# Keys, values and latents ahead of the core's own queries at the start of the projection

### What does this kernel compute?

```python
h = _rmsnorm(x, g_mix[l])
p = jnp.einsum('bsd,dc->bsc', h, w_in)
fq, fk, fv, f_logit, q_lat, kv_lat, k_rope_raw = jnp.split(p, IN_SPLITS, axis=-1)
...
cq = jnp.einsum('bsr,rc->bsc', _rmsnorm(q_lat, g_q), w_q_up)
ckv = jnp.einsum('bsr,rc->bsc', _rmsnorm(kv_lat, g_kv), w_kv_up)
```

### Which lines change?

Blocks 0 and 1 trade places in the loads, the splits and the matmuls. Block 1 now makes both halves of its values in the same pass over the chunks. Query weights have three slots instead of four, and the third is in the rotary key's buffer, whose rows of ones GpSimd now sets after the queries are done. The inverse root of block 1 stands among the splits of the last query weights; the sum of squares of block 0 is taken in block 2, after its first half of keys.

```diff
-        Q_SLOTS = 4
+        Q_SLOTS = 3
+        late_keys = keep["krs"][:, SEQ - 2 * W_Q:]
+        wq = [[t[:, 0, :], t[:, 1, :], late_keys[:, cols(part, W_Q)]] for part, t in enumerate(early_wq)]
...
+        TURN = [1, 0] + list(range(2, BLOCKS))
+        PLACE = {n: i for i, n in enumerate(TURN)}
-        NORMS = [("x", 0), ("x", 1), ("x", 2), ("lat", 1), ("q", 0), ("lat", 2)]
+        NORMS = [("x", 1), ("x", 0), ("x", 2), ("lat", 1), ("q", 0), ("lat", 2)]
...
-                    src, width = (io["w_q"][i], W_Q) if i < KC else (io["w_kv"][i - KC], W_KV)
+                    src, width = (io["w_kv"][i], W_KV) if i < KC else (io["w_q"][i - KC], W_Q)
...
+                    if n == 2:
+                        pool.wait_ge(q_chunk_done, KC)
+                        pool.wait_ge(summed, QTR * (n + 1))
+                        nc.gpsimd.memset(keep["krs"][3 * ROPE:P, :].bitcast(F32), 1.0).then_inc(krs_ones, 1)
...
 (ScalarE)
                 for i in range(2 * KC):
                     if i % 2 == 0:
-                        high(i // KC, i % KC // 2)
+                        high(TURN[i // KC], i % KC // 2)
                     high_weight(i)
+                    if i == KC + Q_SLOTS - 1:
+                        deviation(("x", 1))
+                    elif i == KC + Q_SLOTS + 1:
+                        latent_square(1)
                 for q in range(QTR):
                     high(2, q)
-                deviation(("x", 0))
-                deviation(("x", 1))
-                latent_square(1)
-                high_keys(1)
                 for t in range(2):
                     values(1, t)
+                high_keys(1)
+                deviation(("x", 0))
...
 (VectorE)
                     low_weight(i)
+                    if i == KC + Q_SLOTS - 1:
+                        variance(("x", 1))
+                    elif i == KC + Q_SLOTS:
+                        inverse(("x", 1), rstd[:, 1, :])
+                        by_token(1)
+                    elif i == KC + Q_SLOTS + 1:
+                        read_latent(1)
                 for q in range(QTR):
                     low(2, q)
-                variance(("x", 0))
-                variance(("x", 1))
-                inverse(("x", 1), rstd[:, 1, :])
-                by_token(1)
-                read_latent(1)
                 read_keys(1)
                 rotary_key(1)
+                low_values(1, 0)
+                low_values(1, 1)
+                variance(("x", 0))
                 inverse(("x", 0), rstd[:, 0, :])
                 read_queries()
-                low_values(1, 0)
...
 (TensorE: the chunks of block 1 first, with both v_part of each chunk, then sums(1) and those of block 0)
+                    for m in (2, 3, 4, 5, 0, 1):
+                        if c == 0 and m == 0:
+                            pe.wait_ge(var_done, ORDER["x", 1] + 1)
...
                         if n == 2 and b == 0:
+                            sums(0)
+                        elif n == 2:
                             sums(2)
                             latent_sums(1)
```

More of the change, by code:

```diff
@@ L113, in project @@
         gate_hi = flat[:, V_END:V_END + 2 * BT].bitcast(F32R).rearrange("p (b c) -> p b c", b=2)
-        Q_SLOTS = 4
+        Q_SLOTS = 3
         early_wq = [t[:, 0:2 * W_Q].rearrange("p (s c) -> p s c", s=2) for t in (keep["lat_hi"], keep["lat_lo"])]
-        wq = [[t[:, 0, :], t[:, 1, :], w[:, KC - 1, 0:W_Q], w[:, KC - 2, 0:W_Q]] for t, w in zip(early_wq, (w_hi, w_lo))]
+        late_keys = keep["krs"][:, SEQ - 2 * W_Q:]
+        wq = [[t[:, 0, :], t[:, 1, :], late_keys[:, cols(part, W_Q)]] for part, t in enumerate(early_wq)]
         square, lanes = sb("square", [P, 2, XC, BT]), sb("lanes", [P, XC, BT])
@@ L162, in project @@
         up_landed, up_high, up_ready = sem("up_landed"), sem("up_high"), sem("up_ready")
+        krs_ones = sem("krs_ones")
         rope_done, rope_in, rope_added = sem("rope_done"), sem("rope_in"), sem("rope_added")
@@ L187, in load_x @@
                 def load_x(n, q):
-                    if n > 0:
-                        sp.wait_ge(x_ready, QTR * (n - 1) + q + 1)
-                        sp.wait_ge(squared, QTR * (n - 1) + q + 1)
+                    i = PLACE[n]
+                    if i > 0:
+                        sp.wait_ge(x_ready, QTR * (i - 1) + q + 1)
+                        sp.wait_ge(squared, QTR * (i - 1) + q + 1)
                     src = io["x_own_t"] if n == 0 else io["x_t"][:, cols(n - 1, BT)]
@@ L219, in _ @@
                     if i % 2 == 0:
-                        load_x(i // KC, i % KC // 2)
+                        load_x(TURN[i // KC], i % KC // 2)
                     load_w(i)
-                    if i > KC:
-                        dst, src = consts[i - KC - 1]
+                    if 4 < i < 5 + len(consts):
+                        dst, src = consts[i - 5]
                         sp.dma_start(dst, src).then_inc(const_landed, 16)
@@ L293, in _ @@
                     add_squares(n)
+                    if n == 2:
+                        pool.wait_ge(q_chunk_done, KC)
+                        pool.wait_ge(summed, QTR * (n + 1))
+                        nc.gpsimd.memset(keep["krs"][3 * ROPE:P, :].bitcast(F32), 1.0).then_inc(krs_ones, 1)
+                        pool.wait_ge(krs_ones, 1)
                     if n >= 2:
@@ L315, in high @@
                 def high(n, q):
-                    act.wait_ge(x_landed[q], 16 * (n + 1))
+                    i = PLACE[n]
+                    act.wait_ge(x_landed[q], 16 * (i + 1))
                     if n == 2:
+                        act.wait_ge(v_done, 2)
+                    elif n == 3:
                         act.wait_ge(q_chunk_done, KC)
-                    elif n > 2:
+                    elif n > 3:
                         act.wait_ge(v_done, 2 * (n - 2))
-                    nc.scalar.activation(act_hi[:, n % 2, cols(q, XC), :], x_sb[:, q, :, :], ACT.Copy).then_inc(x_high, 1)
-                    if n > 0 or q >= 2:
-                        act.wait_ge(summed, QTR * n + 1 if q >= 2 else QTR * (n - 1) + 2 + q)
+                    nc.scalar.activation(act_hi[:, i % 2, cols(q, XC), :], x_sb[:, q, :, :], ACT.Copy).then_inc(x_high, 1)
+                    if i > 0 or q >= 2:
+                        act.wait_ge(summed, QTR * i + 1 if q >= 2 else QTR * (i - 1) + 2 + q)
                     nc.scalar.activation(square[:, q % 2], x_sb[:, q, :, :], ACT.Square).then_inc(squared, 1)
@@ L331, in high_weight @@
                         act.wait_ge(gains_landed, 16)
+                    c = i % KC
                     if i < KC:
-                        if i >= Q_SLOTS:
-                            act.wait_ge(q_chunk_done, i - Q_SLOTS + 1)
-                        dst, width = wq[0][i % Q_SLOTS], W_Q
-                    else:
[L338 to L342, removed]
+                        dst, width = w_hi[:, c, :], W_KV
+                    else:
+                        if c >= Q_SLOTS:
+                            act.wait_ge(q_chunk_done, c - Q_SLOTS + 1)
+                        dst, width = wq[0][c % Q_SLOTS], W_Q
                     nc.scalar.activation(dst, w_raw[:, i % RAW, 0:width], ACT.Identity, scale=gains[:, c:c + 1]
@@ L448, in _ @@
                 nc.vector.memset(ones[:, :], 1.0)
-                nc.vector.memset(carry[:, :], 0.0)
-                nc.vector.memset(keep["krs"][3 * ROPE:P, :].bitcast(F32), 1.0).then_inc(consts_set, 1)
+                nc.vector.memset(carry[:, :], 0.0).then_inc(consts_set, 1)
                 def low(n, q):
-                    dve.wait_ge(x_high, QTR * n + q + 1)
-                    hi = act_hi[:, n % 2, cols(q, XC), :].bitcast(F32)
-                    nc.vector.tensor_tensor(act_lo[:, n % 2, cols(q, XC), :], x_sb[:, q, :, :], hi, ALU.subtract
+                    i = PLACE[n]
+                    dve.wait_ge(x_high, QTR * i + q + 1)
+                    hi = act_hi[:, i % 2, cols(q, XC), :].bitcast(F32)
+                    nc.vector.tensor_tensor(act_lo[:, i % 2, cols(q, XC), :], x_sb[:, q, :, :], hi, ALU.subtract
                                             ).then_inc(x_ready, 1)
@@ L459, in low_weight @@
                     dve.wait_ge(w_high, i + 1)
+                    c = i % KC
                     if i < KC:
-                        hi, lo, width = wq[0][i % Q_SLOTS], wq[1][i % Q_SLOTS], W_Q
+                        hi, lo, width = w_hi[:, c, :], w_lo[:, c, :], W_KV
                     else:
-                        hi, lo, width = w_hi[:, i - KC, :], w_lo[:, i - KC, :], W_KV
-                    c = i % KC
+                        hi, lo, width = wq[0][c % Q_SLOTS], wq[1][c % Q_SLOTS], W_Q
                     nc.vector.scalar_tensor_tensor(lo, w_raw[:, i % RAW, 0:width], gains[:, c:c + 1], hi.bitcast(F32),
@@ L471, in variance @@
                     if kind == "x":
-                        dve.wait_ge(sums_done, n + 1)
```

(49 more changed lines are left out.)

### What does the profiler show before the change?

One profiled execution on the slowest core, in us unless ns is written; L12 is line 12 of the kernel. 1 busy time (PEld: TensorE's weight loads), 2 busy tenths in 40 slices (PEclk: granted clock), 3 DMA queues, 4 the chain that ended last, 5 costly groups with the idle time before them and its releaser, 6 DMA issues. The chain is left out here.

```text
span 756.2 us, 11542 instructions; the slowest of 8 cores (737.9 to 756.2 us)
## 1 busy us (share of the span) xinstructions
PE 699.4 (92%) x4430; PEld 619.0 (82%) x4430; DVE 552.4 (73%) x874; ACT 360.1 (48%) x582; POOL 183.4 (24%) x142
## 2 busy tenths in 40 slices
PE   5989999999999986999999887798999999999995
PEld 5978798998998974888888766576889999999884
DVE  5679899999998895677777597997666444445554
ACT  5663424364365545374455454551464444444443
POOL 1243102332241351242112396771000000000001
PEclk9999999999999995699999998997888888889998
DMA  7872322523424049255552300005536555555631
GB/s 201 249 217 67 112 89 84 172 89 111 145 102 161 36 141 216 68 133 149 146 137 57 137 4 0 1 2 188 174 111 200 164 168 166 167 167 169 194 112 55
DMA packets 54958, 95.67 MB, mean 127 GB/s; under 512 B 4500, under 2 KB 39140, under 8 KB 53732
## 3 DMA queue, kind: packets, MB, share of 16 engines
q1 hardware_dynamic: 54904, 94.94, 41.4%
HBM read 76.97 MB, written 17.98 MB: 126 GB/s over the span
## 5 line engine op out<-in xcount | busy, mean ns | idle before, releaser
L677 PE MATMUL psum<-k_work_hi,p_w_hi 128*128 128x256 f32 (+1 forms) x408 | 118.1, 289 | 1.1 <-DVE p_kr_b L523 0.6
L677 PE MATMUL psum<-k_work_hi,p_w_lo 128*128 128x256 f32 (+1 forms) x408 | 114.7, 281 | 0.0
L677 PE MATMUL psum<-k_work_lo,p_w_hi 128*128 128x256 f32 (+1 forms) x408 | 114.6, 281 | 0.0
L677 PEld LDWEIGHTS psum<-k_work_hi,p_w_hi 128*128 128x128 f32 (+1 forms) x408 | 74.2, 182 | 4.3 <-DVE p_w_lo L465 2.8
L677 PEld LDWEIGHTS psum<-k_work_lo,p_w_hi 128*128 128x128 f32 (+1 forms) x408 | 74.2, 182 | 0.5
L677 PEld LDWEIGHTS psum<-k_work_hi,p_w_lo 128*128 128x128 f32 (+1 forms) x408 | 74.2, 182 | 0.0
L1355 POOL TENSOR_TENSOR m_added_up<-m_added_up,k_work_raw 128x512 f32<-128x512 f32 (+5 forms) x48 | 56.8, 1196 | 21.9 <-ACT k_work_raw L1386 20.6
L1703 POOL TENSOR_TENSOR k_q_raw<-k_work_raw,c_last_gain 128x512 f32<-128x512 f32 x2 | 2.6, 1276 | 233.5 <-DVE k_work_raw L1786 233.5
L1425 DVE TENSOR_TENSOR k_work_lo<-k_work_raw,k_work_hi 128x512 fp32r<-128x512 f32 (+5 forms) x48 | 47.8, 1030 | 9.6 <-ACT k_work_raw L1386 9.1
L1107 DVE CUSTOM_DVE_ANT_0 f_scratch<-psum,f_max_masks 128x512 f32<-128x512 f32 x64 | 43.3, 689 | 14.8 <-PE psum L1191 11.0
L1025 ACT ACTIVATE k_work_hi<-psum 128x1024 fp32r<-128x1024 f32 (+3 forms) x32 | 22.4, 701 | 63.3 <-PE psum L1239 56.5
(11 more groups left out here) (294 smaller groups left out, 2279.9 us busy)
## 6 DMA issues: line engine op xcount, KB each, us to landing
k_w_raw<-w_ff SPq DMA_DIRECT2D x64, 512.0 KB, 4.5
k_work_raw<-x_t SPq DMA_DIRECT2D x32, 256.0 KB, 4.6
feat<-p_w_raw SPq DMA_DIRECT2D x32, 256.0 KB, 2.5
f_v<-v_dram SPq DMA_DIRECT2D x8, 1024.0 KB, 6.0
p_w_raw<-w_kv SPq DMA_DIRECT2D x8, 612.0 KB, 6.1
v_dram<-p_w_raw SPq DMA_DIRECT2D x8, 512.0 KB, 3.0
v_dram<-p_v_odd SPq DMA_DIRECT2D x8, 512.0 KB, 3.1
f_ka<-feat SPq DMA_DIRECT2D x8, 512.0 KB
```

The costliest lines, as they stand in the source:

```text
L677: op = nc.tensor.matmul(out, w[i], a[j], start=start and k == 0, stop=stop and k == 2, skip_group_check=shared)
```

### What were the times without the change?

| | us |
|---|---|
| median of 3 runs | 743.85 |
| lowest, highest | 742.7, 745.07 |
| span of the profiled execution, slowest core | 756.2 |
| TensorE (PE) busy in it | 699.4 |
| VectorE (DVE) busy in it | 552.4 |
| ScalarE (ACT) busy in it | 360.1 |
| GpSimd (POOL) busy in it | 183.4 |

### What was expected?

TensorE, almost unbroken but fed by VectorE, bounds the kernel: block 2 starts 3 us earlier, but the later sum delays VectorE's chain to 127 to 130 us, about 1 us net cost; 745.0 us, range 740.5 to 748.5.

### Faster or slower?

The edit cost 0.98% of the run time.

The changed kernel takes 752.4 us (median of 16 runs) against 744.66 us of the kernel before in the same runs: a ratio of 1.0098, 95% interval 1.0078 to 1.0119, so it is slower by about 7 us. Executions in which some cores ran at a clearly lower granted clock than the rest stay in the medians but are left out of the ratios, except one of 753.09 us with everything early (two cores at 0.929), without which that ratio would be 1.0016 and not 1.0032.

What follows compares the result with a forecast made beforehand.

Steps and rivals of the forecast that it cites:

- the pace passes to VectorE: From the second block of keys, reached by TensorE at 63.1 us in the kernel before, VectorE sets the pace.
- the sum stands 11.2 us into block 2: Queries' norm waits for this sum, at about 71.5 us; the inverse begins near 72.5 us instead of 68.1.
- a gain of 3 us turned into a loss of 1: Block 2 begins 3 us earlier, but VectorE's chain ends between 127 and 130 us: about 1 us net cost.
- The length of the chain: VectorE, inverse root to block 3's latents: 58.7 us; two value reads of about 0.7 us leave, contention may save 2.
- the start of block 2: TensorE reaches the second block of keys near 60 us, 3 us earlier than in the kernel before.
- The first matmul: TensorE's start: an estimated 10.9 us instead of 9.0, as the first phase's weights are larger.
- The first phase: TensorE's first matmuls: 30 units of 0.12 us per chunk, about 28 us for eight chunks.
- The query phase: Between first phase and block 2: queries add about 17 us, plus some 3 us of stalls around the first inverse root.

Runs made afterwards that it cites:

- everything early: Changed kernel with rotary tables and three quarters of block 2's activations loaded earlier, block 0's sum ahead of block 2's keys: 744.1 us, ratio 1.0032.
- the sum early: Changed kernel with block 0's sum ahead of block 2's keys and two low value reads ahead of the keys' read: 742.98 and 745.76 us, no ratio.
- the second run: Changed kernel with only block 0's sum ahead of block 2's keys, timed again: 745.35 us, too few executions for a ratio.

### Why was the prediction wrong?

Times in this part are medians of the eight cores of one profiled execution, where no core is named. As a landmark that all kernels share serves the moment at which TensorE sums the squared latents of block 3.

**The main cause.** The changed kernel is about 1% slower (1.0098) because VectorE's long chain through the queries starts later, and TensorE later waits for its end. That chain starts when TensorE has summed block 0's squares, which the change puts 11.4 us into block 2, and on core 0 it lasts 56 us to the landmark. The landmark comes at 134.2 us in the changed kernel and at 127.0 us before. With the sum alone put ahead of block 2's keys, and the value reads that free its bank put first, it came at 128.5 us: 5.7 of the 7.2 us. With the table for the rotary embedding alone loaded earlier it came at 131.8 us: 2.4 of the 7.2 us. In that run block 2 started as early as in the kernel before (63.6 and 63.9 us), and the kernel still took 1.0077 of its time: the late start alone does not explain the loss. With both, and block 2's activations loaded earlier (0.3 us by themselves, not clear of the spread of the cores), the landmark came at 125.9 us, and the kernel took 1.0032 of the time before (0.9999 to 1.0065).

**What was right.** That the pace passes to VectorE, and that the sum stands 11.2 us into block 2 (measured 11.4). The forecast gave that place of the sum a price of about 4 us, a gain of 3 us turned into a loss of 1; with the table early, block 2 started 0.3 us sooner than before and the landmark came 4.8 us later, which makes 5.1. The length of the chain was also right: 58.7 us, less 1.4 for two value reads that leave it and up to 2 for less contention with GpSimd, was forecast from the inverse root to the latents of block 3; from 80.33 to 136.16 us on core 0 it is 55.8.

**The step that failed** is the start of block 2, forecast near 60 us and 3 us earlier than before; it came at 66.2 us, 2.3 us later than the 63.9 us before. The 6.2 us by which it missed match the distance between the loss of 1 us that was forecast and the 7.2 us at the landmark. The terms of that sum, followed on core 0, where block 2 starts at 67.5 us:

- The first matmul came at 11.8 us, not at 10.9; the median of the cores is 11.3. The larger first weights cost a little more than I allowed.
- The first phase took 30.3 us (11.76 to 42.04), not 28. I priced all its matmuls at one every 0.12 us; the first ones come every 0.21 us, up to 15.5 us at least.
- The query phase, the largest miss, took 25.4 us (42.04 to 67.47), not 20. The forecast had 17 us of matmuls and 3 us of stalls from the inverse root among the splits; of that kind there were 1.4 us. The rest I had not seen: the wait of 3.5 us for the split that stands behind the read of the rotary table, and after it a granted clock of 0.50 from 58 to 64 us. The 54 matmuls from 58.49 to 67.47 us took 9.0 us; at one every 0.12 us they would have taken 6.5 (an estimate from these rows), so the clock cost some 2.5 us. With table and activations loaded earlier and the sum moved, the wait was 0.3 us and the clock 1.00 from 56 to 62 us.

**The table could have been seen before the result.** VectorE's new list put a reader of the rotary table between the splits of the fifth and the sixth query weight; SyncE's list had the table's load behind the last weight, whose load waits for the split of the fifth. Reader and load were released by the same event, so nearly all of the load's latency lay on the path: 3.2 us on core 0. In the kernel before the same read came only after all the splits, and VectorE did not wait there.

**The loss that followed the waits.** TensorE's 2.5 us wait for the squared latents of block 3 was followed by a granted clock of 0.58 from 135 to 139 us on core 0. A sum of waits misses that part, as mine did.

**What stays open.** With everything early the landmark is 1.1 us ahead of the kernel before, VectorE's last read of rotary products, in block 8, is 0.7 us behind it (260.9 against 260.2 us), and the kernel is not faster. A granted clock of 0.63 from 129 to 132 us on core 0, behind the wait of 2.5 us that is left, fits (0.55 to 1.00 on the eight cores); it was not tried by itself. Nor were the first matmul, 2.1 us later than before, the three slots, and the wait of 1.4 to 2.5 us for block 2's split activations.

### What carries over to other kernels?

When a piece of work is moved up in one engine's list, look up what it reads, and where the load of that stands in the list of the engine that issues it: a load behind a wait that the same engine releases puts its full latency on the path. When a late engine sets the pace, find the event that starts its chain and put that as early as its operands allow; here the place of one small sum was worth 5.7 us. And test a suspected wait by a landmark further on: ScalarE's wait for the activations of block 2 showed plainly in the trace, and loading them earlier moved the end of VectorE's chain by 0.3 us.

### What did the runs show of the hardware?

- A wait was followed by a lower granted clock on some cores and not on others. Behind the 2.5 us wait with the sum early, core 0 of the second run had 1.00 from 128 to 134 us; with everything early, core 0 had 0.63 from 129 to 132 us. In the changed kernel core 0 had 0.50 from 58 to 64 us, behind the wait of 3.5 us for query weights; core 2 waited 3.2 us at that place and had 1.00 from 56 to 62 us.
- The first matmuls come every 0.21 us although the granted clock reads 1.00 there; in the kernel before they do so too, from 9.0 to 13.4 us.
- In the changed kernel, core 0, VectorE's cast of the rotary key from f32 to fp32r took 1.76 us from 69.44 us, while GpSimd set the ones in the same tensor (69.25 to 71.05 us), and 0.28 us at 137.08 us, with GpSimd idle. The Trainium skill (SBUF — State Buffer, section Who interferes with whom) says that casts in a two-port mode and GpSimd lock each other out of a shared port pair for a whole instruction; the trace agrees with a wait of that kind, 1.48 us longer; that this cast ran in such a mode is not shown.
